# Attention by head pairs, modulation of layer two on TensorE, and an output projection begun with its forgetting half

## The edit

Both attentions go by head pairs. VectorE scales the weights by their reciprocal sums ahead of the transposes, TensorE multiplies values by transposed weights so that the output of two heads comes out feature-major, in 128 partitions, and ScalarE copies it. The modulation of layer two is made on TensorE as rows (eight products of 384 columns per unit, in four groups of 32 columns of the array), copied by ScalarE and summed by three products with ones. The output projection sums the forgetting half first: the features 512 to 1023 are split during the inverses, and the weights in halves of a tile, and the products are dealt out between the steps of the recurrence (`fill`); the half of the recurrence follows. Some tiles get other places, and the forgetting keys are cut as 128, 128 and 16 instead of 16, 128 and 128.

```diff
 # VectorE, first attention
-            def mod_unit(u, ks):                 # 8 scalar products of 128x384 per unit, on VectorE
-            def norm_o(g):                       # tok <- ps * 1/sum, token-major
+            def weights(h):
+                e.wait_ge(S["p_set"], 2 * h + 2)
+                e.reciprocal(rrec[:, 2 * h:2 * h + 2], rsum[:, 2 * h:2 * h + 2]).then_inc(S["rec_set"], 1)
+                for m in range(NM):
+                    v = P_sc[:, h % 2, c0:c0 + w]
+                    e.tensor_scalar(v, v, rrec[:, 2 * h + m:2 * h + m + 1], None, ALU.mult).then_inc(S["p_norm"], 1)
+            def out_parts(b):                    # H and L of two blocks of hf
-            for h in range(HEADS + 3):
-                if 2 <= h < HEADS + 2:
-                    evac(h - 2)
-                if h < HEADS:
-                    scores(h)
-                    mod_unit(h // 2, range(4 * (h % 2), 4 * (h % 2) + 4))
-                if h >= 6 and (h - 6) % 4 == 0:
-                    norm_o((h - 6) // 4)
-            split_h()
+            for g in range(-1, HEADS // 2):
+                if g + 1 < HEADS // 2:
+                    scores(2 * g + 2)
+                    scores(2 * g + 3)
+                if g >= 0:
+                    evac(2 * g)
+                    evac(2 * g + 1)
+                if g >= 3 and g % 2 == 1:
+                    out_parts(g // 2 - 1)
+                if g + 1 < HEADS // 2:
+                    weights(2 * g + 2)
+                    weights(2 * g + 3)
+            out_parts(3)
 # ScalarE, first attention: after the four exponents of pair g
-            e.wait_ge(S["mod_mm"], 19)
-            to_hf()
+                if g >= 1:
+                    unit_copy(g - 1)             # acc1 <- ps, 128x384
+                    output_copy(g - 1)           # hf[:, g] <- ps, 128x256
 # TensorE, first attention
+            def mod1_rows(u):
+                e.wait_ge(raw_in[(N_MOD1 + u) % R], landed(N_MOD1 + u)[1])
+                for k in range(KD):
+                    g = 32 * (k % 4)
+                    ins = e.matmul(ps[g:g + 32, 1, 0:MUW], cpad[:, k, :], w[:, k, :], start=(k < 4), stop=(k >= 4))
+                ins.then_inc(S["mod1_row"], 1)
+            def mod1_sums(u):                    # three products of acc1 with ones
+            for g in range(HEADS // 2):
+                for h in (2 * g, 2 * g + 1):
+                    e.wait_ge(S["p_norm"], 2 * h + 2)
+                    ...                          # three transposes, as before
+                if g >= 1:
+                    mod1_sums(g - 1)
+                mod1_rows(g)
+                if g >= 1:
+                    e.wait_ge(S["hf_done"], 8 * (nx[0]) + g)
+                e.wait_ge(S["pt_ev"], 2 * g + 2)
+                for d in range(2):
+                    e.matmul(ps[DH * d:DH * d + DH, 0, 0:SEQ], v_tok[:, 0, P * g + DH * d:P * g + DH * d + DH],
+                             PT_sc[:, d, 0:SEQ], start=True, stop=False)
+                for d in range(2):
+                    ins = e.matmul(ps[DH * d:DH * d + DH, 0, P:SEQ], v_tok[:, 1, P * g + DH * d:P * g + DH * d + DH],
+                                   PT_sc[:, d, SEQ:384], start=False, stop=True)
+                ins.then_inc(S["o_mm"], 1)
+                if 2 * g + 4 < HEADS:
+                    scores(2 * g + 4)
-            feature_major([(S["o_ev"], 4)] * 2)
 # forgetting attention: the same manner
+            def fox_output(g):                   # TensorE: six products, of 256, 160 and 32 columns
+            def fox_weights(h):                  # VectorE, as weights
+            def fox_copy(g):                     # ScalarE: foT[:, g] <- ps, 128x256
+            def forget_halves():                 # VectorE, ahead of level 6 of the inverses: H, L of features 512..
 # output projection
+            def out_split(i):                    # half a tile of w_out, in two pieces: ScalarE wh, VectorE wl
+            def out_steps(c, m):                 # TensorE: 12 products of the forgetting half, one at a time
+                for k in range(4):
+                    for n, (xa, wb) in enumerate(PASSES):
+                        ins = e.matmul(ps[:, 2 + m + 4 * c, :], (H, L)[xa][:, 4 + k, META + P * m:META + P * m + P],
+                                       wout_part[c][wb][:, k, :], start=(k == 0 and n == 0), stop=False)
+                        yield
             for m in range(NM):
+                fill((first, second)[m], (4, 5)[m])
                 e.wait_ge(S["s_set"], 1 + 4 * m)
                 ...
                 ins.then_inc(S["ws_mm"], 1)
+                fill((first, second)[m], 4)
                 e.wait_ge(S["vn_set"], m + 1)
                 ...
                 if m == 0:
                     ...
                     ins.then_inc(S["ds_mm"], 1)
+                    fill(first, 12)
-            feature_major([(S["og_set"], 2), (S["og_set"], 4)])
-            wo_out(T_WOUT)
+            fill(second, 12)
+            late = out_steps(1, 1)
+            fill(out_steps(1, 0), 13)
+            fill(late, 2)
+            ...                                  # 8 transposes of the recurrence's features, once og_set says so
+            fill(late, 12)
+            for c in range(2):
+                half(T_WOUT + 1, c)
+                for m in range(NM):
+                    ...                          # 12 products of the recurrence's half
```

More of the change, by code:

```diff
@@ L541, in _, with query_products, output_gates @@
                 level_mask(0, g)
[L542 to L551, removed]
+            def query_products():
+                for m in range(NM):
+                    e.wait_ge(S["at_d"], 4 + m)
+                    e.affine_select(out=PT[:, m], in_=PT[:, m], compare_op=ALU.is_ge, fill=0.0, base=0,
+                                    pattern=[[0, GH], [1, P]], channel_multiplier=-1).then_inc(S["at_p"], 1)
+                    e.wait_ge(S["at_p"], 2 * m + 1)
+                    e.tensor_tensor(PT[:, m], PT[:, m], bc(f[:, 1 + m, :], P, P), ALU.mult).then_inc(S["at_p"], 1)
+            def output_gates():
+                e.wait_ge(S["silu_set"], 4)
+                for m in range(NM):
+                    v = zs[:, m, :].rearrange("p (h d) -> p h d", h=GH)
+                    e.tensor_tensor(v, v, gnorm[:, :].unsqueeze(1).broadcast_to([P, GH, P]), ALU.mult).then_inc(S["oz_set"], 1)
             def right_sides(lv):
@@ L584, in _ @@
                     level_mask(lv, g)
+                if lv == 1:
+                    query_products()
                 right_sides(lv)
+                if lv == 6:
+                    output_gates()
         @block.scalar
@@ L733, in _, with unit_copy, output_copy @@
                 next_half(1)
[L734 to L743, removed]
-            e.wait_ge(S["mod_mm"], 19)
-            to_hf()
+            nfo = 8 * nfm[0]
+            def unit_copy(r):
+                e.wait_ge(S["mod1_row"], r + 1)
+                if r >= 2:
+                    e.wait_ge(S["mod_mm"], 18 + r - 1)
+                e.activation(acc1[:, r % 2, :], ps[:, 1, 0:MUW], ACT.Copy).then_inc(S["mod1_acc"], 1)
+            def output_copy(g):
+                e.wait_ge(S["o_mm"], g + 1)
+                e.activation(hf[:, g, META:TT], ps[:, 0, 0:SEQ], ACT.Copy).then_inc(S["hf_done"], 1)
+            for g in range(HEADS // 2 + 1):
+                if g < HEADS // 2:
+                    for h in (2 * g, 2 * g + 1):
+                        for m in range(NM):
+                            c0, w = ((256, 128), (0, 256))[m]
+                            e.wait_ge(S["t_set"], 2 * h + m + 1)
+                            if h >= 2 and m == 0:
+                                e.wait_ge(S["pt_mm"], h - 1)
+                            e.activation(P_sc[:, h % 2, c0:c0 + w], t_sc[:, h % 4, c0:c0 + w], ACT.Exp, scale=-1.0,
+                                         bias=stat[:, 4 + m, h % 4:h % 4 + 1],
+                                         accum_out=rsum[:, 2 * h + m:2 * h + m + 1]).then_inc(S["p_set"], 1)
+                if g >= 1:
+                    unit_copy(g - 1)
+                    output_copy(g - 1)
             split(T_WO + 1, *landed(N_WO1))
@@ L837, in _ @@
                 e.activation(EGb[:, m], ps[:, 6 + m, :].rearrange("p (h c) -> p h c", h=GH), ACT.Exp).then_inc(S["eg_set"], 1)
[L839 to L857, removed]
@@ L859, in _ @@
-            e.wait_ge(S["kn_set"], 3)
-            e.activation(nrm[:, 1, 1], nrm[:, 0, 1], ACT.Sqrt, bias=epsc[:, :]).then_inc(S["rinv_set"], 1)
             def hv(b, n=P, w=P):
                 return ps[0:n, b, 0:GH * w].rearrange("p (h c) -> p h c", h=GH)
+            def fox_copy(g):
+                e.wait_ge(S["fo_mm"], g + 1)
+                e.activation(foT[:, g, :], ps[:, 0, 0:SEQ], ACT.Copy).then_inc(S["fo_ev"], 1)
+            for g in range(FH // 2 + 1):
+                if g < FH // 2:
+                    for h in (2 * g, 2 * g + 1):
+                        for m in range(NM):
```

(197 more changed lines are left out.)

223 lines of the change are left out of this document (91 added, 132 removed).

## What the kernel has to compute

```python
# first block, layer two of two (i = 1)
mod = silu(c) @ w_mod[i] + b_mod[i]              # 1024 x 6144; six parts of 1024
sh1, sc1, g1, sh2, sc2, g2 = split(mod, 6)
h = modulate(rmsnorm(x, norm_mix[i]), sh1, sc1)
q, k, v = split(h @ w_qkv, 3)                    # 16 heads of 64
p = softmax(q @ k.T * 64 ** -0.5 + bias, causal) # 256 keys: one block only
x = x + g1 * ((p @ v) @ w_o)
...
# second block: 16 meta tokens ahead of the 256
o_gdn = gated_delta_rule(...)                    # 4 heads of 128, chunks, l2-normed q and k
logf = log_sigmoid(f_raw + f_bias); c = cumsum(logf)
p = softmax(q @ k.T * 64 ** -0.5 + c_q - c_k, causal)   # forgetting attention: 8 heads of 64
o_fox = p @ v
h = h + concat([o_gdn, o_fox]) @ w_out           # 1024 x 1024: rows 512.. belong to o_fox
h = h + swiglu(rmsnorm(h, ffn_norm), w_gate, w_up, w_down)
```

## Baseline

| what | value |
|---|---|
| time, median of 3 runs | 1092.29 us (1092.12 to 1101.29) |
| profiled execution | 1097.81 us, span of the trace 1096.1 us |
| TensorE products busy | 996.9 us, 91% |
| VectorE busy | 613.5 us, 56% |
| ScalarE busy | 454.1 us, 41% |
| GpSimd busy | 127.4 us, 12% |
| read from memory | 196.45 MB |
| chain of waits, by engine | TensorE 79%, VectorE 12%, DMA 3%, ScalarE 3% |

### Profiler output for the unedited kernel

One profiled execution on the slowest core, in us unless ns is written; L12 is line 12 of the kernel. 1 busy time (PEld: TensorE's weight loads), 2 busy tenths in 40 slices (PEclk: granted clock), 3 DMA queues, 4 the chain that ended last, 5 costly groups with the idle time before them and its releaser, 6 DMA issues.

```text
span 1096.1 us, 16289 instructions
## 1 busy us (share of the span) xinstructions
PE 996.9 (91%) x6503; PEld 881.6 (80%) x6503; DVE 613.5 (56%) x946; ACT 454.1 (41%) x726; POOL 127.4 (12%) x126
## 2 busy tenths in 40 slices
PE   3779999999799789899999969999998789999996
PEld 1349888998797578699998859898788569999995
DVE  1466677876645993655445565734343555454454
ACT  2344434443444321454444453654321344344343
POOL 2012110112000000021111110031453000000000
PEclk9799999999899556899999978999599899999998
DMA  9997777775917754254555524462000124555520
GB/s 324 366 387 280 266 254 281 252 260 206 311 68 269 230 211 173 80 217 165 195 188 196 208 77 154 154 228 81 1 1 1 39 87 144 192 191 192 191 77 38
DMA packets 105889, 198.29 MB, mean 181 GB/s; under 512 B 2467, under 2 KB 46764, under 8 KB 105708
## 3 DMA queue, kind: packets, MB, share of 16 engines
q1 hardware_dynamic: 104380, 192.58, 50.4%
q0 software_dynamic: 1456, 4.97, 1.4%
HBM read 196.45 MB, written 1.09 MB: 180 GB/s over the span
## 4 chain that ended last, share of the span: by engine, by line
PE 79%; DVE 12%; DMA 3%; ACT 3%; issue 2%; POOL 1%; SPq 0%; DVEq 0%; ACTq 0%; POOLq 0%
PE ps L1718 28%; PE ps L1736 15%; PE ps L2007 7%; PE ps L2197 5%; PE ps L1664 4%; PE ps L1857 4%; DMA raw<-in_w_mod 3%; DVE wl L1108 3%; DVE accu L1011 2%; ACT arena L630 1%; PE ps L2115 1%; PE ps L2132 1%; POOL x L443 1%; PE ps L2131 1%; PE ps L1608 1%
## 5 line engine op out<-in xcount | busy, mean ns | idle before, releaser
L1108 DVE TENSOR_TENSOR wl<-raw,wh 128x1024 fp32r<-128x1024 f32 (+1 forms) x288 | 317.2, 1143 | 271.3 <-ACT wh L613 271.3
L613 ACT ACTIVATE wh<-raw 128x1024 fp32r<-128x1024 f32 (+1 forms) x288 | 268.4, 982 | 346.9 <-PE ps L1718 181.9
L1718 PE MATMUL ps<-H,wh 128*128 128x256 f32 x864 | 245.0, 284 | 6.9 <-DVE L L1091 5.9
L1718 PE MATMUL ps<-H,wl 128*128 128x256 f32 x864 | 245.1, 284 | 0.0
L1718 PE MATMUL ps<-L,wh 128*128 128x256 f32 x864 | 244.8, 283 | 0.0
L1718 PEld LDWEIGHTS ps<-H,wh 128*128 128x128 f32 x864 | 165.7, 192 | 10.2 <-issue 9.2
L1718 PEld LDWEIGHTS ps<-L,wh 128*128 128x128 f32 x864 | 165.7, 192 | 0.0
L1718 PEld LDWEIGHTS ps<-H,wl 128*128 128x128 f32 x864 | 165.0, 191 | 0.9
L1736 PE MATMUL ps<-wh,aTh 128*128 128x512 f32 x256 | 101.7, 397 | 1.6 <-DVE wl L1108 1.6
L1736 PE MATMUL ps<-wl,aTh 128*128 128x512 f32 x256 | 101.2, 395 | 0.0
L1736 PE MATMUL ps<-wh,aTl 128*128 128x512 f32 x256 | 101.1, 395 | 0.0
(11 more groups left out here) (357 smaller groups left out, 1643.2 us busy)
## 6 DMA issues: line engine op xcount, KB each, us to landing
raw<-in_w_up SPq DMA_DIRECT2D x16, 2048.0 KB, 8.6
raw<-in_w_down SPq DMA_DIRECT2D x16, 2048.0 KB, 7.8
raw<-in_w_mod SPq DMA_DIRECT2D x12, 2048.0 KB, 16.2
raw<-in_w_in SPq DMA_DIRECT2D x7, 2048.0 KB, 7.7
raw<-in_w_mod SPq DMA_DIRECT2D x12, 1024.0 KB, 7.2
raw<-in_w_qkv SPq DMA_DIRECT2D x6, 2048.0 KB, 17.4
raw<-in_w_mod SPq DMA_DIRECT2D x8, 1536.0 KB, 6.9
raw<-in_w_gate SPq DMA_DIRECT2D x11, 1024.0 KB, 5.2
```

The source lines that it names most:

```text
L613: e.activation(dst, src, ACT.Copy).then_inc(S["split_h"], 1)
L1108: e.tensor_tensor(o, src, i1.bitcast(F32), ALU.subtract).then_inc(S["split_l"], 1)
L1718: ins = e.matmul(ps[:, 4 + b, SEQ * c:SEQ * c + SEQ], w[wb][:, k, P * c:P * c + P], (H, L)[xa][:, k, META:TT], start=(k == 0 and n == 0), ...
```

## On the chip

New time over old: 0.963, so faster.

The changed kernel takes 1053.39 us (median of 4, 1052.67 to 1055.21) where the kernel before takes 1092.20: 38.8 us less, a ratio of 0.963 (95% interval 0.958 to 0.968). The profiled execution of the kernel after took 1055.21 us, with a span of 1053.5 us; that of before lay 5.6 us above its median, so the two traces differ by 42.6 us. The kernel before has executions near 1092 us and others of 1098 to 1102 us, and its trace is one of the longer ones, so some 4 us of the differences in the table belong to that trace and not to the change.

What follows compares the result with a forecast made beforehand. VectorE was taken to bound the first attention, TensorE at half clock the forgetting attention, and chain products and a split the output projection. Savings of 13, 4 and 15 us sum to 32, from 1092 to 1060 us, range 1044 to 1079.

Steps and rivals of the forecast that it cites:

- 13 from the first attention: First attention: modulation products leave VectorE for TensorE; 48 us for eight pairs plus 7, against 68, saves 13 us.
- 4 from the forgetting attention: Forgetting attention: wide products by pairs replace many 64-column products on TensorE, busy all 25.5 us at half clock; saves 4 us.
- 15 from the output projection: Output projection: half the products move into TensorE's waits in the recurrence, the split into VectorE's waits; saves 15 us.
- some 5 us of TensorE per pair at full clock and 9 at half: First attention: transposes, rows, sums, outputs and next scores per pair; 6 us taken, so 48 us for eight pairs.
- beginning and end: First attention: the time around the eight pairs, taken as 7 us.
- The rows were priced at 1.3 us per pair: First attention: 8 row products of 384 columns on TensorE, priced from 16 of 512 in 3.52 us; twice that at 0.57.
- Six transposes: First attention: part of TensorE's work per pair, priced at 417 ns each.
- The feared slower ending: TensorE at half clock, first attention 84 us, forgetting loses 6, recurrence stalls eat 15: 1108 us; slower by over 1%: 0.04.
- exponents and scaling would set the pace: Forgetting attention: after wide products replace the 64-column ones, exponents, normalisation and copies set the pace; 4 us taken.
- 11 for products: Output projection: half of its 48 and 36 chain products move into TensorE's waits in the recurrence; 11 us leave the chain.
- 4.5 for the split of a weight: Output projection: the split ahead of the last tile moves into VectorE's waits; 4.5 us leave the chain.
- pieces in the way: Recurrence: dealt-out pieces that land in its way cost half a microsecond, given back from the output projection's saving.

## Review

### Why the prediction was right, and which term was too small

The forecast was 32 us less, 13 from the first attention, 4 from the forgetting attention and 15 from the output projection. The measured 38.8 us lie on the same side. In the two traces the three stages became shorter by 28.9, 6.1 and 12.9 us, 47.9 in all, and the rest became longer by 5.3 us, 4.9 of them ahead of the first q, k, v product, where TensorE's instructions are the same. So it is in part luck that the sum is off by only 6.8 us: the first attention gained 15.9 us more than its term, and the rest of the account gained less.

The main cause is the relief of VectorE in the first attention. Its scalar products for the modulation of layer two, 34.6 us in 56 instructions and 3.3 us in eight more, set the pace of that stage; TensorE waited for it at a granted clock of 0.57. With these products put back on VectorE and all else changed, the kernel took 1084.7 us, 31.3 us more than the changed one. With them moved to TensorE and the pairs and the projection left as before, it took 1072.5 us, and the stage 49.2 instead of 71.4 us. The pair order is worth 6.7 us on top of that, and nothing without it (74.1 us).

The term that was mis-sized is the first attention. The prediction worked out some 5 us of TensorE per pair at full clock and 9 at half, and took 6, a value between the two, because the clock of before was 0.57. The measured pace is 4.45 us, with TensorE working without a gap at a granted clock of 0.99; eight pairs at that pace are 35.6 us instead of 48. The 68 us from which the prediction started count from the last split of a weight on VectorE, at 356.8 us; on that cut the stage now takes 39.0 us, so beginning and end are 3.4 us where 7 were taken. The half clock was carried over from a stage in which TensorE stood waiting for VectorE; once that wait was gone, the clock rose as well. The Trainium skill, "TensorE: Matmul & The Clock Gate", part 1, says that "the default state is throttled, and activity releases the throttle"; the traces of the first attention agree, with a clock near 0.6 in both kernels that have the modulation on VectorE (0.57 and 0.62) and 0.94 to 1.00 in the four that do not, but in the forgetting attention of before TensorE was busy for 25.5 us on end, by the profile, at 0.50. It is not the rows as such that hold the clock: cut to 8 columns they leave it at 0.94. At half clock the 4.45 us of a pair would be some 8.9 us (an estimate by the ratio of the clocks), and eight of them 71 us, no less than the stage took before, so by that estimate the relief would have gained nothing at the old clock; how the 22 us divide between relief and clock was not measured.

Two prices inside that term were misread, and came out right or harmless by luck. The rows were priced at 1.3 us per pair from 16 products of 512 columns in 3.52 us, taken as full clock; but the 16 records are eight products, for the profile lists each of these float32 products twice (64 row products of the changed kernel stand as x128), and the granted clock there was 0.55. The two errors cancel: eight rows of 384 columns took 1.43 us at full clock. Six transposes were counted at their mean of 417 ns each, 2.5 us, but transposes overlap, and six took 0.80 us.

The feared slower ending, TensorE staying at half clock at 9.5 us per pair, did not come about: the clock was 0.99 there and a pair took less than half of that. Its sum was off as well: 16 us more in the first attention, 6 more in the forgetting attention and none gained at the output make 1114 us, not 1108.

The forgetting attention, for which 4 us were taken, gained 6.1 us in the two traces, and most of that is not the change. The kernel before with nothing but the modulation rows moved has the forgetting attention of before, and took 40.0 us for it where the trace of before has 44.8, at a mean clock of 0.80 instead of 0.70. The changed one took 38.7 us at 0.82, which is 1.3 us less at nearly the same clock. So the change is worth something between 1.3 and 6.1 us here, and the 4 us are neither confirmed nor refuted. That exponents and scaling would set the pace once the 64-column products were gone was right: TensorE, busy without a gap at 0.50 for 25.5 us before, is busy 13.1 of 20.3 us, and the chain passes through ScalarE and VectorE.

The output projection gained 12.9 us where 15 were taken: 11 for products, 4.5 for the split of a weight, less 0.5 for pieces in the way. The products that remain behind the recurrence took 13.4 us up to the last one instead of 25.5, a gain of 12.1, so that term was about right. The recurrence ahead of them became only 1.7 us shorter, where the split less the hindrance should have taken 4 off it; a stage with unchanged instructions varied by as much (61.7 and 63.3 us). Behind the last product 0.9 us were given back, 7.7 instead of 6.8 us up to the first gate product. The order of the products has changed there: before, the second column half was done token tile by token tile, so the first tile was added and normalised while TensorE still had 24 products of the second; now the columns are the outer loop, only 12 products follow the first tile's last one, and VectorE comes to the second tile's additions at 845.7 us, when it has normalised the first, 0.4 us behind the last product. That cause is read from the timeline and the order of the code; it was not tried.

The half microsecond set aside for pieces in the way of the recurrence had the wrong sign: with the forgetting products taken out of the recurrence again, the kernel took 1066.1 us, 12.8 us more, of which 3.5 us were a recurrence that had become slower at a clock of 0.72. The dealt-out products do get in the way at places (the products that open the second chunk start 0.8 us after VectorE has their input ready), but with them the clock was 1.00 from 814.4 us on, after 0.68 just before, and that was worth more.

### What to carry to other kernels

Where one engine sets the pace of a stage and TensorE waits for it at half clock, price TensorE's new work at the clock that it will have when the wait is gone, from a row at full clock, and forecast the two cases apart instead of a pace between them. Independent products that are dealt out into the waits of a dependent chain can pay twice, as they did here: the work behind the chain shrank by 9.8 us, and the chain itself, at the higher clock, by 3.5. Before a difference of a few microseconds in one stage is put down to a change, look at the same stage in a run that leaves it alone: here 4.8 of 6.1 us were there without the change. And do not price an instruction by its mean time when several overlap; divide the busy time by the count.

### What the runs showed of the hardware

Without a gap is not enough for the full clock: in the kernel before, the forgetting attention had TensorE busy 25.5 of 25.5 us by the profile, and the granted clock was 0.50 all that time. The same instructions had 0.66 over 19.5 busy microseconds in the run with the modulation rows alone, so it does not hang on the instructions of that stage alone either.

One scaling on VectorE in the forgetting attention took 2.33 us, where the 16 of its line have a median of 0.35 us. The timeline of the kernel after shows GpSimd at work in those microseconds:

```profile
742.84 2.47 POOL L539 TENSOR_TENSOR Al<-AT,gate 128x512 f32<-128x512 f32 x2
...
743.07 2.68 DVE L1510 TENSOR_SCALAR P_f<-P_f,rrec 128x144 f32<-128x144 f32 x2
```

The two instructions of VectorE, 2.68 us together, start after GpSimd's first product has started; the long one ends about 745.4 us, as GpSimd's second product does (745.3 us), and TensorE's transposes wait for the pair. The Trainium skill, "SBUF — State Buffer", "SBUF: two separate sides", says that VectorE in some of its modes and GpSimd take a shared pair of ports as an exclusive lock, and the other blocks; the trace agrees with that, and the pair took 2.68 to 2.70 us beside the same products of GpSimd in the three other traces that have the changed forgetting attention. VectorE's instructions that read from PSUM, in the 2 us before beside GpSimd's other products, kept their usual 0.3 to 0.4 us.

The first 86 us differ between kernels whose TensorE instructions are the same there: TensorE had a granted clock of 1.00 between 50 and 58 us in the trace of before and 0.50 in that of after, and the first large product of the first layer started at 82.0 and 85.9 us. In the other four traces it started between 82.9 and 85.8 us, so up to 3.9 us of a difference between two traces can arise here.
